# A hybrid encoder layer on one Trainium2 core: last stage joined to the experts' stage, and the conditioning matrix read in three column groups by row parts

## The chip, the core and the metric

The kernel runs on one core of one Trainium2 chip. The metric is the device time of one execution in microseconds, as the median of several executions; lower is better. In the profile PE is TensorE's matmuls and PEld its weight loads, DVE is VectorE, ACT ScalarE, POOL GpSimd and SP SyncE, and L12 is line 12 of the kernel.

## What is computed

One layer for 512 tokens of width 1024, all in float32. First a token mixer (one input projection, gated DeltaNet heads in both directions, neighbourhood attention, an output projection), then a mixture of 32 experts of which each token uses two. A vector c gives six modulation vectors of 1024 through `silu(c) @ w_ada + b_ada`, w_ada being 1024 x 6144. The parts of the reference that the change touches, cut short:

```python
mod = silu(c) @ w_ada + b_ada
h = rmsnorm(x, g_pre_mix) * (1 + scale1) + shift1
proj = h @ w_in
...
y = sum over e of combine[:, e] * (silu(t @ w_gate[e]) * (t @ w_up[e])) @ w_down[e]
out = x1 + gate2 * rmsnorm(y, g_post_ffn)
```

combine has two nonzero weights per token, so y is the weighted sum of two rows that two experts have written.

## The kernel before

`build` (L2069) runs six stages one after the other: project, attend, delta, route, experts, finish. `end_stage` (L163) clears each stage's semaphores and puts a barrier of all engines behind it. Within a stage every engine runs its own program, written out by hand, and they meet only at semaphores.

**project** (L236). SyncE loads cols, an identity and x, and then nineteen items of 2 MB in the order of ITEMS (L210): twelve blocks of w_ada and seven of w_in. Four blocks of w_ada come first, then w_in block 0, and the other eight lie between the later blocks of w_in. They go through a ring of three slots of 4096 columns: item n is issued once item n-3 has been used (`items_done`, L226). A block of w_ada is 512 of its columns, all 1024 rows, so that each piece read from memory is 512 floats:

```python
at = b * 512 if kind == "ada" else IN_AT[b]
src = dram["w_ada" if kind == "ada" else "w_in"][:, at:at + 512]
```

For a block of w_ada, TensorE (`ada`, L362) makes eight products of 32 x 512, one for each 128 rows, in four strips of 32 output partitions beside each other; strip j sums the row parts j and j+4. ScalarE copies the bank (`ada_rows`, L454), TensorE turns it by four transposes (`ada_columns`, L372), and VectorE adds up the four strips and then the bias (`ada_sum`, L532): one such pass a block, twelve in all. The first four blocks give shift and scale of the first norm; only with these can ScalarE make hT from the transposed x (L476), which TensorE transposes (L398) behind block 3.

The projection is 28 tiles of 128 columns, four to a block of w_in, each of 24 matmuls of 128x512 (L381). VectorE casts each tile's weights to a high part (`high_part`, L541 to L546) and GpSimd subtracts it for the low part (L355); the same is done with hT (L570, L573). For tiles 0 to 11 VectorE also computes a convolution of five taps (L592, L595). From tile 20 on it copies the tile out (L641), and behind each of these tiles TensorE sums squares (L429), which VectorE (L649, L651, L653) and ScalarE (L525) turn into norms. TensorE's L429 of tile g waits for L649 of the tile before the last. `ada_before` (L217) says where the later blocks' passes stand: TensorE's behind the first tile of the following block of w_in, VectorE's at the tile with f % 4 == 2.

**route** makes the output projection, norms, router and the lists of tiles. **experts** (L1773) runs over some 46 tiles of 32 rows, for which 32 experts' weights (6 MB each) come through three buffers that SyncE refills (L1805). The last step of a tile is VectorE's copy of y into one of two buffers (L1947). GpSimd waits for it and stores the 128 KB to the DRAM tensor rows (L1891), then waits for that store and frees the buffer.

**finish** (L1953) comes behind the barrier. GpSimd gathers two rows for each token by eight indirect DMAs of 512 KB (L1977). For each of four tiles of 128 tokens, ScalarE multiplies the first by its weight (L2012), VectorE adds the second (L1992), ScalarE squares (L2019), VectorE and ScalarE make the root of the mean (L1997, L1999, L2021), VectorE multiplies by it and by the gate (L2001), GpSimd adds x1 (L1983; VectorE for the last tile, L2005) and SyncE stores (L2030).

Of the kernel before, what the change touches and what calls it, by code (L numbers as in the profile page):

```python
# [131 lines left out]
class Kernel:  # L132
# [84 lines left out]
def ada_before(b):  # L217

    n = ITEMS.index(("in", b))
    m = n  # L220
    while ITEMS[m - 1][0] == "ada" and m > 4:
        m -= 1
    return [a for _, a in ITEMS[m:n]]
# [12 lines left out]
def project(k):  # L236
# [45 lines left out]
    s_abias = k.sem("s_abias")  # L282
# [39 lines left out]
    with nc.Block() as block:  # L322
        @block.sync
        def _(sp):
# [3 lines left out]
            for n, (kind, b) in enumerate(ITEMS):  # L328
                if n >= RING_SLOTS:
                    items_done(sp, k, n - RING_SLOTS + 1)  # L330
                at = b * 512 if kind == "ada" else IN_AT[b]
                src = dram["w_ada" if kind == "ada" else "w_in"][:, at:at + 512]
                sp.dma_start(k.view(RING_AT + (n % RING_SLOTS) * SLOT, KC, 512),
                             src.rearrange("(c p) n -> p c n", p=P)).then_inc(s_slot[n % RING_SLOTS], 16)
# [26 lines left out]
        def _(pe):  # L361
            def ada(a, w):  # L362

                if a >= 2:
                    pe.wait_ge(s_ared, a - 1)
                for c in range(KC):
                    j = c % 4
                    mm = pe.matmul(psA[a % 2][32 * j:32 * (j + 1), :], condpad[:, c, :], w[:, c, :],  # L368
                                   start=(c < 4), stop=(c >= 4))
                mm.then_inc(k.s_ada, 1)  # L370

            def ada_columns(a):  # L372
                pe.wait_ge(s_arow, a + 1)
                for m in range(4):
                    mm = pe.transpose(psA[a % 2][:, m * P:(m + 1) * P], partial[a % 2][:, m * P:(m + 1) * P], ident)
                mm.then_inc(s_acol, 1)

# [10 lines left out]
            for n, (kind, b) in enumerate(ITEMS):  # L388
                w = k.view(RING_AT + (n % RING_SLOTS) * SLOT, KC, 512)
                if kind == "in" and b == 0:  # L390

                    for c in range(KC):
                        if c >= 6:
                            pe.wait_ge(s_hT, c - 5)
                        for t in range(TT):
                            if c == 0:
                                pe.wait_ge(s_xn, t + 1)
                            mm = pe.transpose(k.banks[2 + c % 6][:, t * P:(t + 1) * P],  # L398
                                              x_sb[:, t, c * P:(c + 1) * P], ident)
                        mm.then_inc(s_xT, 1)  # L400
                    pe.wait_ge(s_hT, KC)
                pe.wait_ge(s_slot[n % RING_SLOTS], 16 * (n // RING_SLOTS + 1))
                if kind == "ada":
                    ada(b, w)
                    if 1 <= b < 4:
                        ada_columns(b - 1)
                    if b == 3:
                        ada_columns(b)
                    continue
                for m in range(FC):  # L410
# [20 lines left out]
                    if m == 0:  # L431
                        for a in ada_before(b):
                            ada_columns(a)
# [18 lines left out]
        def _(act):  # L452
            act.wait_ge(k.s_cols, 16)
            def ada_rows(a):  # L454
                act.wait_ge(k.s_ada, a + 1)
                if a >= 2:
                    act.wait_ge(s_acol, a - 1)
                act.activation(partial[a % 2], psA[a % 2][:, :], ACT.Copy).then_inc(s_arow, 1)
# [9 lines left out]
            for a in range(4):  # L468
                ada_rows(a)
# [10 lines left out]
            for f in range(NDN + 1):  # L480
                if f % FC == 0:
                    for a in ada_before(f // FC):
# [22 lines left out]
            for f in range(NDN + FC, NDN + 2 * FC):  # L505
                if f % FC == 0:
                    for a in ada_before(f // FC):
# [10 lines left out]
            for g in range(2 * FC):  # L518
                if g % FC == 0:
                    for a in ada_before((NDN + 2 * FC + g) // FC):  # L520
# [10 lines left out]
        def _(dve):  # L531
            def ada_sum(a):  # L532

                dve.wait_ge(s_acol, a + 1)
                out = k.mod[:, 4 * a:4 * a + 4]
                parts = psA[a % 2][:, :].rearrange("p (m j r) -> p m j r", m=4, r=32)[:, :, :, 0]
                dve.tensor_reduce(out, parts, AX.X, ALU.add).then_inc(s_ared, 1)
                dve.wait_ge(s_ared, a + 1)
                dve.tensor_tensor(out, out, k.col(C_BADA + 4 * a, 4), ALU.add).then_inc(s_abias, 1)
# [20 lines left out]
            for a in range(4):  # L560
                ada_sum(a)
            dve.wait_ge(s_abias, 4)
# [16 lines left out]
            for f in range(NDN):  # L579
                if f % FC == 2:  # L580
                    for a in ada_before(f // FC):
# [32 lines left out]
            for a in ada_before(3):  # L614
# [12 lines left out]
            for a in ada_before(4):  # L627
# [3 lines left out]
            for f in range(NDN + 2 * FC, NT):  # L631
                if f + 3 < NT:
                    high_part(f + 3)
                if f % FC == 2:
                    for a in ada_before(f // FC):
                        ada_sum(a)
                if f == NT - FC:
                    dve.wait_ge(s_acol, 12)
# [1134 lines left out]
def experts(k):  # L1773
# [22 lines left out]
    s_end = k.sem("s_end")  # L1796
    s_free = k.sem("s_free")
    s_router = k.sem("s_router")
# [4 lines left out]
    with nc.Block() as block:  # L1803
        @block.sync
        def _(sp):  # L1805
            load_expert(sp, k, 2, 2, parts=(0, 1))

            for position in range(BUFFERS, NE):
# [5 lines left out]
                load_expert(sp, k, position, j, parts=(2,))  # L1814

        @block.tensor
        def _(pe):
# [61 lines left out]
            for e in range(ROUNDS * BUFFERS, NE):  # L1879
                expert(e, ROUNDS, e % BUFFERS)  # L1880

        @block.gpsimd
        def _(pool):
# [4 lines left out]
            with pool.Fori(0, total) as w:  # L1888
# [8 lines left out]
            pool.sem_inc(s_end, 1)  # L1897

        @block.scalar
        def _(act):  # L1900
            total = tiles_of_all(act)
            act.wait_ge(s_x, 1)
            act.activation(x, psX[:, 0:XQ], ACT.Copy).then_inc(s_xout, 1)
            with act.Fori(0, total) as w:
# [8 lines left out]
                act.activation(x, psX[:, 0:XQ], ACT.Copy).then_inc(s_xout, 1)  # L1913

        @block.vector
        def _(dve):
# [17 lines left out]
            k.rows_and_weights(dve, s_router)  # L1934
# [165 lines left out]
```

## Time and profile before

| | us |
|---|---|
| median of 3 runs | 1149.07 |
| lowest and highest | 1146.99, 1149.96 |
| the profiled execution, its own time | 1141.53 |
| its span, first to last instruction | 1139.6 |

The profiled execution is one more run, a little faster than the three. Stages in its span, by the first and last instructions of each: project up to 246, attend, delta and route up to about 600 (the expert weights begin to load at 517), experts up to 1105, finish from 1106 to 1139.6. Times of a timeline are us from the span's start. A bracket behind a row of a timeline gives how long the engine sat idle before it and what ended that.

### The profile page before, as it was taken

What the parts mean: (1) busy time and instruction counts of PE and PEld (TensorE: products, weight loads), DVE (VectorE), ACT (ScalarE), POOL (GpSimd) and SP (SyncE); (2) the same over time, 40 slices, a digit from 0 to 9 for tenths busy, and PEclk for the clock granted to TensorE, in tenths of its full rate; (3) what the DMA queues carried; (4) which work ended last, traced back from release to release, by engine and by line L of the source; (5) the groups of instructions that cost most, each with busy time, mean ns of one, the idle gap of its engine ahead of it and who ended that gap; (6) DMA issues with size and microseconds to landing.
All of it is one profiled execution on the core that took longest, in us unless ns stands there. A gap on an engine that the chain in (4) does not pass through costs nothing. (4 is left out here: it accounts for less than half of the span.)

```text
span 1139.6 us, 31873 instructions
## 1 busy us (share of the span) xinstructions
PE 927.7 (81%) x13600; PEld 606.3 (53%) x13601; DVE 433.4 (38%) x802; ACT 282.4 (25%) x544; POOL 179.4 (16%) x149
## 2 busy tenths in 40 slices
PE   3599999977799999989966997599898677696930
PEld 0477776554488989984433553254454333353410
DVE  1689923887555564631643111011111101011105
ACT  3222221125622222230221321122222111121203
POOL 0333433232121040000001000000000000000014
PEclk9899999988899999999997998899898988898875
DMA  9845546100410000009157799999999999999945
GB/s 346 291 145 183 191 148 221 57 0 1 80 41 3 4 4 4 4 18 407 58 221 266 270 406 406 408 407 406 405 405 406 408 408 405 407 407 406 405 162 196
DMA packets 88333, 268.32 MB, mean 235 GB/s; under 512 B 13568, under 2 KB 13824, under 8 KB 88000
## 3 DMA queue, kind: packets, MB, share of 16 engines
q1 hardware_dynamic: 80480, 256.86, 58.9%
q0 software_dynamic: 7776, 10.30, 2.7%
q8 instruction: 65, 1.06, 0.4%
q14 instruction: 12, 0.10, 0.0%
HBM read 258.93 MB, written 8.14 MB: 234 GB/s over the span
## 5 line engine op out<-in xcount | busy, mean ns | idle before, releaser
L1842 PE MATMUL bank<-upper 128*32 128x256 f32 x2048 | 139.8, 434 | 60.9 <-DMA upper<-in_w_up 57.7
L381 PE MATMUL bank<-parts 128*128 128x512 f32 x672 | 160.2, 397 | 9.2 <-ACT upper L476 9.2
L381 PEld LDWEIGHTS bank<-parts 128*128 128x128 f32 x672 | 126.3, 190 | 42.3 <-ACT upper L476 9.4
L1842 PEld LDWEIGHTS bank<-upper 128*32 128x32 f32 x2048 | 73.3, 124 | 125.3 <-issue 86.6
L1891 POOL DMA_DIRECT2D rows<-upper x46 | 32.0, 695 | 467.1 <-issue 255.8
L1825 PE MATMUL bank<-upper 128*32 128x256 f32 x1504 | 101.1, 387 | 5.2 <-DVE upper L1931 4.5
L355 POOL TENSOR_TENSOR parts<-upper,parts 128x1024 fp32r<-128x1024 f32 x28 | 70.5, 2520 | 149.6 <-DVE parts L546 149.6
L1907 ACT ACTIVATE upper<-bank 128x128 f32<-128x128 f32 x46 | 12.8, 278 | 309.0 <-PE bank L1842 309.0
L1941 DVE TENSOR_TENSOR upper<-upper,bank 128x128 f32<-128x128 f32 x46 | 13.2, 288 | 180.1 <-ACT upper L1907 180.1
L972 PE MATMUL bank<-upper 64*64 64x64 f32 x2304 | 77.1, 218 | 3.5 <-ACT upper L1149 2.8
L1842 PE MATMUL bank<-lower,upper 128*32 128x256 f32 x896 | 57.1, 412 | 24.1 <-DMA lower<-in_w_up 18.6
L972 PEld LDWEIGHTS bank<-upper 64*64 64x64 f32 x2304 | 72.0, 135 | 4.4 <-ACT upper L1149 3.3
L1859 PE MATMUL bank<-lower,upper 128*32 128x256 f32 x1056 | 71.0, 384 | 0.0
L972 PE MATMUL bank<-lower 64*64 64x64 f32 x2048 | 69.1, 219 | 0.9 <-issue 0.8
L1944 DVE COPY upper<-bank 128x256 f32<-128x256 f32 x46 | 19.6, 425 | 132.0 <-PE bank L1832 132.0
L972 PEld LDWEIGHTS bank<-lower 64*64 64x64 f32 x2048 | 64.5, 135 | 2.7 <-issue 1.7
L1825 PEld LDWEIGHTS bank<-upper 128*32 128x32 f32 x1504 | 44.5, 111 | 36.3 <-DVE upper L1931 4.8
L595 DVE SCALAR_TENSOR_TENSOR upper<-upper 128x512 f32<-128x512 f32 x48 | 60.2, 1255 | 1.7
L1489 PE MATMUL bank<-upper 128*128 128x512 f32 x128 | 57.7, 609 | 2.0 <-PEq L166 2.0
L1907 ACT ACT_TABLE_LOAD x46 | 59.0, 1283 | 0.8
L1842 PEld LDWEIGHTS bank<-lower,upper 128*32 128x32 f32 x896 | 30.5, 119 | 49.9 <-issue 33.0
L368 PE MATMUL bank<-upper 128*32 128x512 f32 x192 | 26.8, 690 | 21.6 <-DMA upper<-in_w_ada 21.6
(293 smaller groups left out, 1092.7 us busy)
## 6 DMA issues: line engine op xcount, KB each, us to landing
lower<-in_w_down SPq DMA_DIRECT2D x22, 2048.0 KB, 25.0
upper<-in_w_up SPq DMA_DIRECT2D x21, 2048.0 KB, 24.6
upper<-in_w_gate SPq DMA_DIRECT2D x21, 2048.0 KB, 23.7
upper<-in_w_ada SPq DMA_DIRECT2D x12, 2048.0 KB, 12.2
lower<-in_w_gate SPq DMA_DIRECT2D x11, 2048.0 KB, 24.2
lower<-in_w_up SPq DMA_DIRECT2D x11, 2048.0 KB, 25.1
upper<-in_w_down SPq DMA_DIRECT2D x10, 2048.0 KB, 24.8
upper<-in_w_in SPq DMA_DIRECT2D x7, 2048.0 KB, 11.9
```

The lines of the kernel that those rows point to most:

```text
L355: pool.tensor_tensor(w_low[f % 4], weights_of(f), w_high[f % 4], ALU.subtract).then_inc(k.s_split, 1)
L368: mm = pe.matmul(psA[a % 2][32 * j:32 * (j + 1), :], condpad[:, c, :], w[:, c, :], start=(c < 4), stop=(c >= 4))
L381: mm = pe.matmul(out, left, right[:, c, :], start=(c == 0 and i == 0), stop=(c == KC - 1 and i == 2))
L595: ins = dve.scalar_tensor_tensor(dst, src[:, t:t + T], w, dst, ALU.mult, ALU.add)
L972: mm = pe.matmul(bank[rows, h * CH:(h + 1) * CH], left[rows, h, :], right(rows, h, d), start=True, stop=True)
L1489: mm = pe.matmul(psY[t % 2][i][:, :], mixT[:, part * FC + c, t * P:(t + 1) * P], w_out[part][:, c, i * 512:(i + 1) * 512], start=(part == ...
L1825: mm = pe.matmul(psX[strip, 0:XQ], sel[:, t, :], h2[:, t, q * XQ:(q + 1) * XQ], start=(t == 0), stop=(t == TT - 1))
L1842: mm = pe.matmul(psGU[strip, 0:2 * HQ], xT[:, c % (XQ // P), c // (XQ // P), :], gate_up[j][:, :, c, q * HQ:(q + 1) * HQ], start=(c == 0), ...
L1859: mm = pe.matmul(psY[strip, 0:XQ], heT[:, c, :], down[j][:, c, q * XQ:(q + 1) * XQ], start=(c == 0), stop=(c == DE // P - 1))
L1891: pool.dma_start(dram["rows"][bass.ds(row, SL), :].rearrange("r (h n) -> h r n", h=NQ), y[:, bass.ds(pool.snap(here, min_val=0, max_val=XQ ...
L1907: act.activation(silu, psGU[:, 0:HQ], ACT.Silu).then_inc(s_silu, 1)
L1944: dve.tensor_copy(xT.rearrange("p a b c -> p (a b c)"), psXT[:, 0:KC * SL]).then_inc(s_xTout, 1)
```

## The change

Two edits. In project, w_ada is taken in three groups of 2048 columns, each in four parts of 256 rows, and ITEMS keeps its order: item a is part a % 4 of group a // 4. A load is still 2 MB, now read in rows of 2048 floats. Each part gives eight products as before, strip j being the columns j*512 to j*512+511, and a group's four parts are summed in one PSUM bank. So there is one copy, one pass of four transposes and one addition (strips plus bias) a group, three in all. Six of x's eight blocks of transposes move ahead of the wait for part 3.

In the last stages, everything of finish moves into the block of experts, and the barrier between them goes; finish is empty, and `end_stage` returns at once where a stage has no semaphores. GpSimd's loop of stores ends one tile sooner; ScalarE issues the last one, and the gathers wait for it alone. VectorE makes eight diagonal matrices of the weights, TensorE makes the weighted sums as diagonal times gathered rows into eight PSUM banks, ScalarE squares from PSUM, VectorE multiplies by the gate from PSUM and at last by the root while adding x1. GpSimd adds nothing any more.

```diff
     def end_stage(self):
+        if not self.local:
+            return
...
-def ada_before(b):
+PARTS = 4
+ADA = 4 * 512
+def groups_before(b):
...
-    return [a for _, a in ITEMS[m:n]]
+    return [a // PARTS for _, a in ITEMS[m:n] if a % PARTS == PARTS - 1 and a >= PARTS]
...
+                if kind == "ada":
+                    at, part = b // PARTS * ADA, b % PARTS * 2 * P
+                    sp.dma_start(k.view(to, 2, ADA),
+                                 dram["w_ada"][part:part + 2 * P, at:at + ADA].rearrange("(c p) n -> p c n", p=P)
...
             def ada(a, w):
-                if a >= 2:
-                    pe.wait_ge(s_ared, a - 1)
-                for c in range(KC):
-                    j = c % 4
-                    mm = pe.matmul(psA[a % 2][32 * j:32 * (j + 1), :], condpad[:, c, :], w[:, c, :],
-                                   start=(c < 4), stop=(c >= 4))
+                g, part = divmod(a, PARTS)
+                if part == 0 and g >= 2:
+                    pe.wait_ge(s_ared, g - 1)
+                for i in range(2):
+                    c = 2 * part + i
+                    for j in range(4):
+                        mm = pe.matmul(psA[g % 2][32 * j:32 * (j + 1), :], condpad[:, c, :], w[:, i, j * 512:(j + 1) * 512],
+                                       start=(c == 0), stop=(c == KC - 1))
...
+                    for c in range(6, KC):
+                        transpose_x(c)
                     pe.wait_ge(s_hT, KC)
+                if kind == "ada" and b == PARTS - 1:
+                    for c in range(6):
+                        transpose_x(c)
                 pe.wait_ge(s_slot[n % RING_SLOTS], 16 * (n // RING_SLOTS + 1))
                 if kind == "ada":
                     ada(b, w)
-                    if 1 <= b < 4:
-                        ada_columns(b - 1)
-                    if b == 3:
-                        ada_columns(b)
+                    if b == PARTS - 1:
+                        ada_columns(0)
...
             def ada_sum(a):
                 dve.wait_ge(s_acol, a + 1)
-                out = k.mod[:, 4 * a:4 * a + 4]
-                parts = psA[a % 2][:, :].rearrange("p (m j r) -> p m j r", m=4, r=32)[:, :, :, 0]
-                dve.tensor_reduce(out, parts, AX.X, ALU.add).then_inc(s_ared, 1)
-                dve.wait_ge(s_ared, a + 1)
-                dve.tensor_tensor(out, out, k.col(C_BADA + 4 * a, 4), ALU.add).then_inc(s_abias, 1)
+                strips = psA[a % 2][:, :].rearrange("p (m j r) -> p j m r", m=4, r=32)[:, :, :, 0]
+                dve.tensor_tensor(k.mod[:, 16 * a:16 * a + 16].rearrange("p (j m) -> p j m", m=4), strips,
+                                  k.col(C_BADA + 16 * a, 16).rearrange("p (j m) -> p j m", m=4),
+                                  ALU.add).then_inc(s_ared, 1)
...
+            pe.wait_ge(s_diag, 2 * TT)
+            for t in range(TT):
+                pe.wait_ge(s_gather[t], 32)
+                for half in range(2):
+                    for i in range(2):
+                        mm = pe.matmul(k.banks[2 * t + half][:, :], diag[:, i, t, :],
+                                       picked[:, i, t, half * 512:(half + 1) * 512], start=(i == 0), stop=(i == 1))
+                    mm.then_inc(s_sum, 1)
...
-            with pool.Fori(0, total) as w:
+            with pool.Fori(0, total - 1) as w:
...
-            pool.sem_inc(s_end, 1)
+            pool.wait_ge(s_weights, 1)
+            pool.wait_ge(s_last, 16)
+            for t in range(TT):
+                for i in range(2):
+                    pool.indirect_dma_start(picked[:, i, t, :], None, dram["rows"][0:ROWS_OUT, :],
...
+            row = act.value_load(k.item_row[0:1, bass.ds(total - 1, 1)], min_val=0, max_val=ROWS_OUT)
+            act.wait_ge(s_yout, total + START)
+            act.wait_ge(s_free, total + START)
+            act.dma_start(dram["rows"][bass.ds(row, SL), :].rearrange("r (h n) -> h r n", h=NQ),
+                          y[:, bass.ds(act.snap(there, min_val=0, max_val=XQ), XQ)]).then_inc(s_last, 16)
+            for t in range(TT):
+                for half in range(2):
+                    act.wait_ge(s_sum, 2 * t + half + 1)
+                    act.activation(junk[:, t, half, :], k.banks[2 * t + half][:, :], ACT.Square,
+                                   accum_out=ss[:, half, t:t + 1]).then_inc(s_sq, 1)
+                act.wait_ge(s_ms, 3 * t + 3)
+                act.activation(rstd[:, t:t + 1], rstd[:, t:t + 1], ACT.Sqrt).then_inc(s_root, 1)
...
+                    dve.tensor_scalar(diag[:, i, t, :], ident, k.weight[i][:, t:t + 1], None, ALU.mult).then_inc(s_diag, 1)
             dve.wait_ge(k.s_spread[3], 16)
...
+                def times_gain(half):
+                    c = slice(half * 512, (half + 1) * 512)
+                    dve.wait_ge(s_sq, 2 * t + half + 1)
+                    dve.tensor_tensor(total_y[:, t, c], k.banks[2 * t + half][:, :], gt2[:, c],
+                                      ALU.mult).then_inc(s_gated, 1)
...
+                dve.scalar_tensor_tensor(total_y[:, t, :], total_y[:, t, :], rstd[:, t:t + 1], x1[:, t, :],
+                                         ALU.mult, ALU.add).then_inc(s_out, 1)
```

Left out: between `times_gain(0)` and `times_gain(1)` VectorE adds the two halves' sums of squares, scales them and takes the reciprocal; SyncE's four stores of the output follow its loads of experts; and a register of ScalarE that is updated once a tile says which y buffer is the last.

## Rows read from the trace of the kernel before

**Rows 1.** The page: GB/s that the DMA engines moved, in 40 equal slices.
```profile
GB/s 346 291 145 183 191 148 221 57 0 1 80 41 3 4 4 4 4 18 407 58 221 266 270 406 406 408 407 406 405 405 406 408 408 405 407 407 406 405 162 196
```

**Rows 2.** Busy time by stretch: PE, PEld, DVE, ACT, POOL; then PEclk, DMA share, GB/s.
```profile
57.00:200.00 143.00, 142.80 (x705) 107.25 (x704) 94.39 (x107) 30.57 (x50) 52.76 (x21) 1.00 0.50 177
700.00:1085.00 385.00, 309.49 (x4585) 161.28 (x4585) 50.08 (x140) 77.80 (x140) 24.10 (x35) 0.90 1.03 407
```

**Rows 3.** Timeline of the start: start us, length, engine, line, operation, [idle before <-releaser].
```profile
31.62 1.92 PE L368 MATMUL bank<-upper 128*32 128x512 f32 x16 [2.90 <-DMA upper<-in_w_ada]
...
37.01 1.29 DVE L546 CAST parts<-upper 128x1024 fp32r<-128x1024 f32 x2 [1.48 <-DMA upper<-in_w_in]
...
47.61 1.65 PE L381 MATMUL bank<-parts 128*128 128x512 f32 x3 [9.19 <-ACT upper L476]
```

**Rows 4.** Busy time by stretch while x and then w_ada load; last number GB/s.
```profile
6.00:10.00 4.00, 0.00 (x0) 0.00 (x0) 0.00 (x0) 0.07 (x1) 0.00 (x0) 1.00 1.02 410
12.00:31.00 19.00, 10.01 (x56) 2.53 (x56) 3.77 (x10) 5.84 (x11) 0.00 (x0) 1.00 1.05 387
```

**Rows 5.** Timeline of TensorE, projection tiles 4 to 7 and one column pass.
```profile
78.53 5.75 PE L381 MATMUL bank<-parts 128*128 128x512 f32 x24
...
84.11 0.60 PE L375 MATMUL bank<-upper 128*128 128x128 f32 x4
...
84.46 16.61 PE L381 MATMUL bank<-parts 128*128 128x512 f32 x72
```

**Rows 6.** Timeline around 200 us: VectorE's chain and TensorE's wait for it.
```profile
196.15 0.69 DVE L546 CAST parts<-upper 128x1024 fp32r<-128x1024 f32 x1 [5.33 <-DMA upper<-in_w_in]
196.76 0.68 DVE L641 COPY upper<-bank 128x512 f32<-128x512 f32 x1
...
203.54 2.35 DVE L539 TENSOR_TENSOR upper<-upper 128x4 f32<-128x4 f32 x1
...
206.10 0.68 DVE L641 COPY upper<-bank 128x512 f32<-128x512 f32 x1
...
207.53 1.69 PE L429 MATMUL bank<-upper 128*128 128x512 f32 x2 [2.75 <-DVE upper L649]
```

**Rows 7.** Busy time by stretch with a low granted clock (columns as in rows 2).
```profile
207.90:211.30 3.40, 3.40 (x14) 0.59 (x16) 2.87 (x1) 0.50 (x1) 0.00 (x0) 0.50 0.02 5
1102.40:1110.00 7.60, 0.00 (x0) 0.00 (x0) 0.00 (x0) 0.00 (x0) 2.64 (x3) 0.50 0.20 53
```

**Rows 8.** Timeline of the tail, from the last tile's y on.
```profile
1098.28 0.42 DVE L1947 COPY upper<-bank 128x256 f32 x1 [0.73 <-PE bank L1859]
1099.43 0.69 POOL L1891 DMA_DIRECT2D rows<-upper  x1 [12.51 <-DVE upper L1947]
1106.75 1.05 POOL L1977 DMA_INDIRECT lower<-rows,upper  x1 [6.63 <-PEq L1972]
...
1113.47 1.15 ACT L2012 ACTIVATE lower<-lower,upper 128x1024 f32<-128x1024 f32 x1 [17.28 <-DMA lower<-rows,upper]
...
1117.31 1.15 ACT L2012 ACTIVATE lower<-lower,upper 128x1024 f32<-128x1024 f32 x1 [2.70 <-DMA lower<-rows,upper]
...
1131.39 0.16 DVE L1999 RECIPROCAL upper<-upper 128x1 f32<-128x1 f32 x1
...
1134.83 1.23 DVE L2005 TENSOR_TENSOR lower<-lower,upper 128x1024 f32<-128x1024 f32 x1
```

**Rows 9.** DMA issues of the tail: size, us from issue to landing.
```profile
out<-lower SPq DMA_DIRECT2D x4, 512.0 KB, 2.6
rows<-upper POOLq DMA_DIRECT2D x1, 128.0 KB, 4.2
```

**Rows 10.** Line L1489 from 540 to 548 us (PE, PEld, clock, DMA), and two shapes of the route stage.
```profile
540.00:548.00 8.00, 8.00 (x20) 3.61 (x19) 1.00 0.68 271
...
L1646 DVE SCALAR_TENSOR_TENSOR upper<-upper 128x1024 f32<-128x1024 f32 x4 | 5.1, 1285 | 1.2 <-ACT upper L1597 1.2
...
L1587 ACT ACTIVATE upper<-bank 128x512 f32<-128x512 f32 x8 | 4.8, 595 | 32.0 <-PE bank L1489 32.0
```

More of the change, by code:

```diff
@@ L481, in _ @@
                 if f % FC == 0:
-                    for a in ada_before(f // FC):
+                    for a in groups_before(f // FC):
                         ada_rows(a)
@@ L580, in _ @@
                 if f % FC == 2:
-                    for a in ada_before(f // FC):
+                    for a in groups_before(f // FC):
                         ada_sum(a)
@@ L613, in _ @@
             high_part(16)
-            for a in ada_before(3):
+            for a in groups_before(3):
                 ada_sum(a)
@@ L626, in _ @@
             high_part(20)
-            for a in ada_before(4):
+            for a in groups_before(4):
                 ada_sum(a)
@@ L1795, in experts @@
     s_down, s_yout, s_store = k.sem("s_down"), k.sem("s_yout"), k.sem("s_store")
-    s_end = k.sem("s_end")
     s_free = k.sem("s_free")
+    s_last = k.sem("s_last")
+    s_weights = k.sem("s_weights")
+    s_diag = k.sem("s_diag")
+    s_gather = [k.sem(f"s_gather{t}") for t in range(TT)]
+    s_sum = k.sem("s_sum")
+    s_sq = k.sem("s_sq")
+    s_gated = k.sem("s_gated")
+    s_ms = k.sem("s_ms")
+    s_root = k.sem("s_root")
+    s_out = k.sem("s_out")
+    s_stored = k.sem("s_stored")
+    x1, gt2 = k.view(M_X1, TT, D), k.view(M_GT2, D)
+    picked, total_y = k.view(0, 2, TT, D), k.view(2 * TT * D, TT, D)
+    junk = k.view(4 * SLOT, TT, 2, 512)
+    diag = k.view(5 * SLOT, 2, TT, P)
+    ss, rstd = k.misc(2, TT), k.misc(TT)
     s_router = k.sem("s_router")
@@ L1901, in _ @@
             total = tiles_of_all(act)
+            there = act.alloc_register("y_last")
+            act.reg_mov(there, XQ)
             act.wait_ge(s_x, 1)
@@ L1975, in _ @@
             for t in range(TT):
                 for i in range(2):
-                    pool.indirect_dma_start(picked[:, i, t, :], None, dram["rows"][0:ROWS_OUT, :],
-                                            bass.IndirectOffsetOnAxis(ap=k.row[i][:, t:t + 1], axis=0)
-                                            ).then_inc(s_gather[t], 16)
-            for t in range(TT - 1):
-                pool.wait_ge(s_scaled, t + 1)
-                pool.tensor_tensor(total[:, t, :], total[:, t, :], x1[:, t, :], ALU.add).then_inc(s_out, 1)
@@ L2035, in layout, with finish @@
+def finish(k):
+    pass
 def layout(i):
```

151 lines of the change are left out of this document (53 added, 98 removed).

## The prediction

> **What bounds the kernel now.** I read the profile's slices first: the transfer rate is uneven through the first half and then flat at 405 to 408 GB/s nearly to the end [rows 1], so there is not one bound but several. The table by stretch confirms the two main ones [rows 2]: from 57 to 200 us TensorE is busy 142.80 of 143.00 us with the DMA engines half used, so the input projection is bound by TensorE; from 700 to 1085 us the DMA share is 1.03 at 407 GB/s, so the experts are bound by their weights. Nothing in between waits for a fixed time. What the first stage gives back therefore moves every later stage, the start of the expert loads too, by the same amount. The tail after the last tile is a serial chain and gives back in full.
>
> The sum is made against the profiled execution: 1141.53 us, span 1139.60. It ran 7.5 us below the median shown (1149.07). I carry the difference over to that median.
>
> **Start, before the first projection.** The early transfers stand in one queue: the fourth conditioning block's matmuls wait for their load until 31.62, and 5.39 us later, at 37.01, the first cast of weights has waited for w_in [rows 3]; 2.097 MB at 387 GB/s are 5.42 us. TensorE starts its products at 47.61, released by ScalarE's eighth h tile [rows 3], which hangs on that cast, as VectorE splits h only behind it. So the time of the start is the sum of the loads, not TensorE's. The change leaves their bytes alone but reads 8 KB rows instead of 2 KB pieces. The trace has no 8 KB row. Pieces of 2 KB go at 387 GB/s, x with its 4 KB rows at 410 [rows 4], the experts with 4 KB rows at 407 [rows 2]. Bounds for 8 KB: 387 (no gain) and 410 (2.097 MB in 5.11 us, 0.31 gained each). I take the nearest row, 407: 5.15 us instead of 5.42, some 0.25 saved, four loads, **1.0 us**. The moved transposes (24 of 32 ahead of block 3's load) fill a wait; the three removed column passes, copies and reductions lay in waits too. The new first chain (block 3's matmuls, 1.92, then a copy, four transposes and one add) ends before w_in is there, as it did: cost 0, hidden by that load. If the cover were gone, those 1.92 us and what follows would stand on the path.
>
> **Projection to 177 us.** TensorE-bound, so each column pass that goes counts. Tile 4 with the pass behind it took 84.46 - 78.53 = 5.93 us; the 72 matmuls of the three tiles after it 16.61, or 5.54 each [rows 5]. A pass costs 0.4. Blocks 4, 5 and 6 lose theirs (block 7's place keeps the group's pass): 3 x 0.4 = **1.2 us**. The conditioning matmuls keep their number, shape and strips (8 per block before and after, four strips beside each other), so 0. VectorE's two small operations a block have slack there, with TensorE never waiting for them [rows 2]. The bound below is 0.35 a pass, from its start to the next tile's (84.11 to 84.46), above 0.60, its busy time [rows 5].
>
> **Projection after 177 us.** Here one mechanism is worth more than the work removed. Ahead of 206.10 VectorE meets two block sums. The add of the first, four elements wide, takes 2.35 us from 203.54 on, beside GpSimd's subtraction; the next copy starts only at 206.10, and TensorE waits 2.75 us for the result at 207.53 [rows 6]. Its clock then stands at 0.50 from 207.9 to 211.3 [rows 7]: 3.4 us of work at 1.2 instead of 2.4 GHz, 1.7 us lost. With three groups nothing is summed at this place. The copy, which reads a PSUM bank and took 0.68 at 196.76 [rows 6], beside GpSimd too, comes at 203.4, the result at 204.1, when TensorE is just through with tile 23 (207.53 - 2.75). Gains: 2.75 + 1.7. The last w_in load, which comes behind two conditioning blocks and is waited for 5.33 us at 196.15 [rows 6], gives 2 x 0.25 more; the two passes saved ahead of it vanish in this very wait, so I cost them at nothing. That makes tile 24 start 4.95 earlier. Then ScalarE's copy of the last group, queued behind its square roots, holds the columns back by about 0.4, and VectorE's last two block sums shrink to one add. I take **4.8 us** at the end of the stage; bounds 2.5 (a new wait of TensorE for VectorE keeps most of the gap or the clock dip) and 5.3.
>
> **Tail.** Before: y is written at 1098.70, GpSimd issues its store at 1099.43, which lands 4.2 us later [rows 9]; then come semaphore clearing and barrier, and the first gather at 1106.75; the first pair of rows is there at 1113.47, 6.72 later [rows 8]. After: ScalarE issues the last store at once. SyncE's stores of 512 KB landed in 2.6 us [rows 9], for four times the bytes; 4.2 is the upper bound, 2.0 I take as the lower. With 0.2 for the issue and 2.4, landing is at 1101.3. GpSimd's resumption: between nothing and the 0.73 that it took from y to its store (1098.70 to 1099.43) [rows 8]; I take 0.5, first gather 1101.8, first pair 1108.5. The eight gathers keep their queue and are GpSimd's only work; ScalarE has nothing but the tail behind the store, and VectorE builds the eight diagonal tiles of 128 x 128 in the 9.8 us from y to the first pair.
> TensorE now makes 16 products of 512 columns, 32 instructions. From 540 to 548 us TensorE took 20 such instructions in 8.00 us [rows 10], 0.40; with the few transposes between I take 0.42, so 13.6 us for 32 at full clock and 27.2 at half. The clock is at 0.50 from 1102.4 on, TensorE being idle [rows 7]. The recovery at 207.9 had 3.4 us of work at half clock [rows 7], so I take 13.6 + 1.7 + 0.25 to fill = 15.6: last sum at 1124.1. The second pair is there 3.8 us after the first [rows 8], while its predecessor keeps TensorE 5 us, and even at 3.8 a pair the fourth comes at 1120.0, when TensorE wants it at 1120.3; so TensorE, not the gathers, paces this. VectorE needs 0.7 + 0.5 + 0.7 + 1.29 = 3.2 a token tile, just below 3.4. Behind the last sum: Square 0.60 [rows 10] and its accumulator 0.2, three small operations at 0.16 [rows 8] with gaps 0.55, the second half's gain 0.7 (as the copy of the same tile shape from PSUM [rows 6]), last addition 1.29 [rows 10], gaps 0.2 = 3.5, so 1127.6 against 1136.06 before [rows 8]: **8.45 us**. The final store and end stay at 3.5. GpSimd has no additions there any more, so VectorE's last operation, with both inputs in SBUF, is costed as alone.
> One rule speaks against a term. The Trainium skill's page DMA: Bandwidth & Descriptors, section Anatomy of one DMA, fits a transfer that GpSimd issues with 2.0 us plus bytes over 436 GB/s; by it the old store of 128 KB took 2.3 us, moving it to ScalarE gains nothing but issue, and this term would be 1.9 us smaller. The row has 4.2, and the row decides.
>
> **Sum:** 1.0 + 1.2 + 4.8 + 8.45 = 15.5 us with rounding. 1141.5 - 15.5 = 1126.0 for an execution like the profiled one; from the median, 1149.07 - 15.5 = **1133.6**.
>
> **Rivals.** (a) TensorE's clock never rises in the tail: if the products of a token tile are done before the next pair, each burst starts at half clock, 27.2 instead of 15.3 us, 11.9 lost, gain 3.6: 1145.5. For it: nothing but gaps of gather waits could lie between the bursts. Against: pairs come 3.8 us apart at worst, and at half clock a tile's products take 6.8, so no gap can form before the clock is up. The Trainium skill's page TensorE: Matmul & The Clock Gate, section HAM oscillation, describes a kernel where every burst behind a DMA wait starts cold; by it the time would be the one just given. The one clock drop that this prediction quotes followed an idle stretch of TensorE of 2.75 us [rows 6, 7], and token tiles that wait for nothing leave none. 8%.
> (b) The first stage's gain is swallowed before the experts, by a load or VectorE: only the tail is left, 1149.07 - 8.45 = 1140.6. Against: [rows 2]. 9%.
> (c) Slower than before: the 8 KB rows load badly, since only 256 pieces instead of 1024 feed 16 queues. Six loads lie on the path (four at the start, two ahead of the last w_in). Without their gain the change has 14.0 us to lose, so this decides from 2.33 us a load, 7.75 instead of 5.42, or 271 GB/s. At half rate each costs 5.4 more: 32.4 - 14.0 = 18.4 slower, 1167.5. Against: the rate rises from 2 to 4 KB rows [rows 4]. 4%.
> My case has the remaining 79%.
>
> **Range.** Upper bounds of the terms: no load gain 1.5, pass 0.2, last projection 2.0, store 1.8, rarely together: about 4 less gain, 1138; the runs shown scatter by 1.5 each way, and (b) is taken in: 1141. Lower: 0.8 + 0.5 + 1.5 more, with scatter 1129. What can be told from no change is 0.3%, 3.4 us: faster means under 1145.6. (c) with what lies between is 4% slower; half of (a) and 1% of failure to act are 5% same; 91% faster.
>
> **What would show it.** Right: conditioning loads about 5.2 us apart; TensorE's products start near 46.6; no wait of TensorE for VectorE's L649 operation near 200 us and clock 1.00 there; the projection ends about 7 us earlier; first gather about 5 us after the last tile; 32 products in 15 to 16 us with the clock up after some 3.4 us; the experts at 407 GB/s as before. Wrong: loads no faster than 5.4, a new wait at the last w_in, clock 0.50 through the tail, a store of ScalarE that lands after 4 us, or a gather that TensorE waits for between token tiles.

## The result, and the profile after

| | before | after |
|---|---|---|
| median, us | 1148.03 (4 runs, 1146.43 to 1149.96) | 1133.72 (4 runs, 1132.98 to 1135.89) |
| span of the profiled execution | 1139.6 | 1134.3 |
| projection's end (first matmul of attend) | 246.84 | 239.59 |
| from there to the last y | 851.9 | 859.8 |
| last y to the end | 40.9 | 34.9 |

The time is 0.9879 of before, 95% interval 0.986 to 0.9899: 14.3 us less, where 15.5 were forecast. The two profiled executions are only 5.3 apart, and the table shows why: 7.25 gained in the projection and 6.0 in the tail, while the work between them, which the change leaves alone, took 8.0 longer. That loss needs an explanation of its own, below.

**Start and stages.** Busy time by stretch of the kernel after (PE, PEld, DVE, ACT, POOL, then clock, DMA share, GB/s):

```profile
57.00:200.00 143.00, 143.00 (x697) 107.33 (x696) 96.24 (x101) 28.90 (x47) 52.02 (x21) 1.00 0.47 177
700.00:1085.00 385.00, 309.56 (x4585) 162.20 (x4585) 50.20 (x141) 77.80 (x140) 24.11 (x35) 0.90 1.03 407
12.00:29.00 17.00, 11.26 (x67) 3.82 (x68) 3.09 (x6) 4.20 (x8) 0.00 (x0) 1.00 1.01 423
...
1110.70:1115.60 4.90, 4.90 (x6) 2.16 (x7) 0.32 (x1) 0.69 (x2) 2.50 (x3) 0.50 0.96 341
...
1116.20:1127.00 10.80, 10.80 (x26) 4.56 (x24) 8.08 (x17) 5.91 (x16) 0.00 (x0) 1.00 0.44 178
```

The first two rows are the bounds of [rows 2] again: TensorE full in the projection, the experts at 407 GB/s. The third answers to the second of [rows 4]: 423 GB/s with 8 KB rows, where 2 KB pieces gave 387. The last two are the sums of the tail, at half clock and at full. The timeline of the start, kernel after:

```profile
20.05 3.64 PE L381 MATMUL bank<-upper 128*32 128x512 f32 x16 [1.23 <-DMA upper<-in_w_ada]
23.75 0.38 SPq L343 DMA_DIRECT2D upper<-in_w_in  x1
...
25.02 1.92 PE L381 MATMUL bank<-upper 128*32 128x512 f32 x16 [1.33 <-DMA upper<-in_w_ada]
...
30.00 1.92 PE L381 MATMUL bank<-upper 128*32 128x512 f32 x16 [0.29 <-DMA upper<-in_w_ada]
...
36.27 1.29 DVE L560 CAST parts<-upper 128x1024 fp32r<-128x1024 f32 x2 [2.55 <-DMA upper<-in_w_in]
37.05 5.19 POOL L366 TENSOR_TENSOR parts<-upper,parts 128x1024 fp32r<-128x1024 f32 x2 [35.95 <-DVE parts L560]
37.48 5.04 DVE L583 CAST parts<-upper 128x512 fp32r<-128x512 f32 x2
...
46.85 1.22 PE L404 MATMUL bank<-parts 128*128 128x512 f32 x2 [10.95 <-ACT upper L491]
```

Parts come 4.98 apart and the fourth chain of conditioning matmuls stands at 30.00 instead of 31.62, but w_in is there only 0.74 earlier than in [rows 3] (36.27 against 37.01), and the products start 0.76 earlier. The load of w_in is issued at 23.75, just when the second chain has freed its slot; the experiments come back to this. Between w_in and the products lie two casts of 5.04 us together, beside GpSimd's subtractions of 5.19. The same view around 200 us:

```profile
193.26 0.69 DVE L560 CAST parts<-upper 128x1024 fp32r<-128x1024 f32 x1 [4.24 <-DMA upper<-in_w_in]
...
200.45 0.68 DVE L654 COPY upper<-bank 128x512 f32<-128x512 f32 x1
200.61 2.37 POOL L366 TENSOR_TENSOR parts<-upper,parts 128x1024 fp32r<-128x1024 f32 x1 [4.20 <-DVE parts L560]
...
201.88 1.10 PE L445 MATMUL bank<-upper 128*128 128x512 f32 x2
202.91 3.64 PE L381 MATMUL bank<-upper 128*32 128x512 f32 x32
```

No sum stands ahead of the copy, L445 has no wait in brackets where L429 in [rows 6] had 2.75, and the granted clock is 1.00 from 204 to 211.3. The last w_in is still waited for, 4.24 us by VectorE. The tail, as the chain that ended last shows it (start, length, what it was):

```profile
1099.64 3.49 DMA rows<-upper
...
1103.18 0.85 issue
1104.03 1.05 POOL lower L1942
...
1105.38 5.18 DMA lower<-rows,upper
1110.57 0.14 issue
1110.70 16.63 PE bank L1919 x32
...
1127.36 0.70 ACT upper L1974 x2
...
1129.32 1.28 DVE lower L2038
```

The chain is now store, gather, TensorE, and a short end. The last y is written at 1099.42; in the kernel before the first gather came 8.05 us after y [rows 8], now 4.61.

### The profile page after: what moved, and what is told of

Its sections match the earlier page's. It is cut to its first block and busy times, and to the rows that moved or that the text cites. A ratio compares the mean times of both kernels' runs of the same rounds, so it can differ in the third digit from the quotient of the medians.

```text
span 1134.3 us, 31813 instructions
## 1 busy us (share of the span) xinstructions
PE 944.1 (83%) x13596; PEld 616.0 (54%) x13597; DVE 426.0 (38%) x796; ACT 274.2 (24%) x540; POOL 169.0 (15%) x145
## 5 line engine op out<-in xcount | busy, mean ns | idle before, releaser
L1502 PE MATMUL bank<-upper 128*128 128x512 f32 x128 | 60.5, 633 | 2.1 <-PEq L168 2.1
L1875 PEld LDWEIGHTS bank<-lower,upper 128*32 128x32 f32 x896 | 31.3, 121 | 50.8 <-issue 34.9
L2003 DVE TENSOR_TENSOR upper<-upper 128x128 f32 x46 | 13.5, 293 | 82.9 <-issue 82.9
## 6 DMA issues: line engine op xcount, KB each, us to landing
upper<-in_w_gate SPq DMA_DIRECT2D x21, 2048.0 KB, 23.8
```

Source lines behind the costliest of these rows:

```text
L1502: mm = pe.matmul(psY[t % 2][i][:, :], mixT[:, part * FC + c, t * P:(t + 1) * P], w_out[part][:, c, i * 512:(i + 1) * 512], start=(part == ...
L1875: mm = pe.matmul(psGU[strip, 0:2 * HQ], xT[:, c % (XQ // P), c // (XQ // P), :], gate_up[j][:, :, c, q * HQ:(q + 1) * HQ], start=(c == 0), ...
L2003: dve.tensor_tensor(sel, places, place, ALU.is_equal).then_inc(s_sel, 1)
```

## The experiments

A ratio below is the time over that of the kernel before, run beside it on the same chip, with its 95% interval in brackets.

**Each half alone.** One kernel has only the edit of the conditioning matrix, the other only the joined tail; together their diffs are the change's.

```diff
 e1: before + groups, parts and 8 KB rows in project; experts and finish as before
 e2: before + experts and finish of after; project as before
```

> Kernel before with the conditioning groups alone. The sum's theory: the projection ends about 7 us earlier (before 246.8, in the changed kernel 239.6 for the next stage's first matmul) and all of it reaches the end: about 1148.0 - 7 = 1141. The rival (what the first stage gives back is swallowed before the experts, as the two profiled executions taken alone suggest, in which the last tile's y came at 1098.70 and 1099.42): within 1 us of before, about 1147.5, with the projection still 7 us shorter.

> Kernel before with the joined last stage alone. From y to VectorE's last operation it should take 31.2 us as in the changed kernel, instead of 37.4: 6.2 us less, about 1141.8. If the first stage's gain is swallowed, this kernel alone must hold all of the measured 14.3: about 1134. If the sum of the prediction was right in this term: 8.45 less, 1139.6.

The conditioning alone: 0.9919 (0.9893 to 0.9945), 1136.06 us beside 1145.54 of before; the projection ends at 238.05, and y to the end is 40.5. The tail alone: 0.9938 (0.9913 to 0.9962), 1138.70; the projection ends at 246.44, and y to the end is 35.6. So 9.3 and 7.1 us, whose sum, 16.4, agrees with the 14.3 of both within the intervals. The first stage's gain does reach the end, and the tail's is real by itself: neither interval holds 1.

**Row length.** The kernel after, with each part stored as four strips and read by two transfers of 1 MB in pieces of 2 KB; the products and sums are the same.

```diff
-sp.dma_start(k.view(to, 2, ADA), w_ada[part:part + 2 * P, at:at + ADA] ...)
+for c in range(2):
+    sp.dma_start(k.view(to, 4, 2, 512)[:, :, c, :], w_ada[part + c * P:part + (c + 1) * P, ...] ...)
```

> The changed kernel with the same parts of w_ada, but laid out so that each transfer is again in pieces of 2 KB (two transfers of 1 MB a part). If the length of the rows makes the loads faster: four loads of 5.4 instead of 5.0 us at the start, so TensorE's products start 1 to 1.6 us later, and another 0.5 to 1 us is lost at the last load of w_in: 1.5 to 2.5 us slower than the changed kernel. If not: no difference in the times between the conditioning blocks.

Busy time by stretch of this kernel:

```profile
12.00:29.00 17.00, 8.20 (x48) 1.69 (x48) 3.09 (x6) 4.18 (x8) 0.00 (x0) 0.93 1.05 387
```

387 GB/s are back. Products start at 47.74, the projection ends at 242.08, 2.5 later than in the first profile of after, and 3.4 and 2.3 later than in the two others. So row length is worth some 2.5 of the stage's 7.25, and grouping the other 4.8. That is read from traces: the time, 0.9919 (0.9891 to 0.9947), can't be told from that of after. The edit also doubles the number of transfers, which this run doesn't separate from the length of the rows.

**The sums at 200 us, taken away and put back.** The kernel before, with the two block sums of tile 22 moved behind L649; and the kernel after, with two reductions and two additions of the old sizes put there, whose results nobody reads.

```diff
 e4 (before):
-                if f % FC == 2:
+                if f % FC == 2 and f != 22:
...
+                if f == 22:
+                    for a in ada_before(f // FC):
+                        ada_sum(a)
 e11 (after), ahead of the copy of tile 22:
+                if f == 22:
+                    for i in range(2):
+                        dve.tensor_reduce(spare[:, 2 * i, :], 16 columns of the bias, AX.X, ALU.add)
+                        dve.tensor_tensor(spare[:, 2 * i + 1, :], 4 columns, 4 columns, ALU.add)
```

> Kernel before, with the two block sums that stood ahead of the copy of tile 22 put behind the operation that TensorE waits for. The theory: TensorE's wait of 2.75 us at 207.5 and the dip of its clock vanish, but VectorE's own chain keeps the 2.8 us, so that it bounds the last three tiles: projection's end about 2 us earlier, about 1146. If the wait alone was the price: 4.4 us earlier, 1143.6. If VectorE's chain bounded all along: 0.

Timeline of e4:

```profile
205.44 1.17 DVE L539 TENSOR_TENSOR upper<-upper 128x4 f32<-128x4 f32 x1
...
218.45 1.15 PE L375 MATMUL bank<-upper 128*128 128x128 f32 x8 [1.78 <-ACT upper L458]
```

Moving them: TensorE's wait and the clock's drop are gone (clock 1.00 from 204 to 211.3), but the projection ends at 245.19, only 1.65 earlier than in before's profile and 1.25 earlier than in e2's, which has the same first stage. The time, 0.9993 (0.9973 to 1.0014), shows no difference, nor could it show one so small. The sums now delay the reciprocal behind them (one addition still took 1.17), and TensorE meets a new wait, for ScalarE's copy, of 1.78.

> The kernel after, with two pairs of small VectorE operations (a reduction of 16 numbers a row into 4, and an addition of 4) put back where the kernel before had its first two block sums, between the parts of the conditioning matrix near 200 us; their results are not read. Theory: an addition falls beside GpSimd's subtraction and takes about 2.35 us as it did before, TensorE then waits some 2 to 2.75 us for the vector's conversion and its clock dips after that, and the projection ends up to 4.4 us later, near 243 to 244 us. Rival: what was gained at the projection's end is the smaller number of tensors and loads, not these sums; then no wait for VectorE appears and the end stays at 238.5 to 240 us.

Timeline of this kernel, in which L446 is L445 of after:

```profile
199.73 0.16 DVE L655 TENSOR_TENSOR upper<-upper 128x4 f32<-128x4 f32 x1
...
199.82 2.38 POOL L367 TENSOR_TENSOR parts<-upper,parts 128x1024 fp32r<-128x1024 f32 x1 [4.20 <-DVE parts L561]
199.88 2.33 DVE L655 TENSOR_TENSOR upper<-upper 128x4 f32<-128x4 f32 x1
202.13 0.68 DVE L660 COPY upper<-bank 128x512 f32<-128x512 f32 x1
...
203.55 1.77 PE L446 MATMUL bank<-upper 128*128 128x512 f32 x2 [2.47 <-DVE upper L668]
```

This is [rows 6] over again: an addition of four elements takes 2.33 us, begins just behind GpSimd's subtraction and ends with it (202.20 and 202.21); the next copy starts then, and TensorE waits 2.47. The three small operations ahead of the subtraction took 0.16 to 0.17. The next 32 conditioning matmuls take 4.61 us instead of 3.64, the pair ahead of them 1.77 instead of 1.10: 1.6 lost to the clock. The projection ends at 242.36, against 238.7 to 239.7 in three profiles of the kernel after (239.59, 238.71, 239.74): 2.6 to 3.7 later. From the first product to that end it takes 196.34 us, against 192.3 to 193.1 in the seven other profiled executions with this first stage: 3.2 to 4.1 more. In the time, 0.9919 (0.9894 to 0.9943) beside 0.9893 (0.9876 to 0.991) of after, this is the right direction and no more. The Trainium skill, page SBUF — State Buffer, section SBUF: two separate sides, says that a VectorE operation with two inputs in SBUF, or in a mode that uses two ports, and one of GpSimd take turns at a shared port pair, for a whole instruction each; by that rule the addition waits for the subtraction, and the trace agrees: the two end 0.01 us apart. VectorE's operation L662, which reads a PSUM bank, was not held: in the kernel after it took 0.68 us at 201.05, in the midst of the subtraction from 200.61 on. The two casts at 37.48 there, 5.04 us beside 5.19 of GpSimd, where one alone takes 0.41, were held likewise, though each has one input.

**The last store and the sums of the tail.** Three edits to the kernel after: GpSimd issues the last store as before (e5); TensorE is kept busy from y to the first pair by 13 products that nobody reads (e6); the weighted sums go back to ScalarE and VectorE, with GpSimd adding x1 for three tiles, in the joined stage (e7). The kernel after ran beside them (e8).

```diff
 e5: -            with pool.Fori(0, total - 1) as w:
     +            with pool.Fori(0, total) as w:
     (and ScalarE's dma_start, s_last and its wait are removed)
 e6: +            for _ in range(13):
     +                pe.matmul(k.banks[7][:, :], ident, x1[:, 0, 0:512], start=True, stop=True)
 e7: -                        mm = pe.matmul(k.banks[2 * t + half][:, :], diag[:, i, t, :], picked[...] ...)
     +                    act.activation(total_y[:, t, :], picked[:, 0, t, :], ACT.Copy, scale=weight0)
     +                    dve.scalar_tensor_tensor(total_y[:, t, :], picked[:, 1, t, :], weight1, total_y[:, t, :] ...)
```

> The changed kernel, the last store again issued by GpSimd, still without a barrier. In the profile of the changed kernel ScalarE's store takes 3.5 us from its trigger and GpSimd 0.85 more until the first gather, 4.61 from y. Before, GpSimd's issue came 0.73 after y and landed 4.2 after that. Theory now: the store's path by ScalarE gains little, y to first gather becomes 5.3 to 5.8 us, so 0.7 to 1.2 slower, which the time itself will hardly tell; the prediction's sum would have it 1.9 to 2.5 slower.

The chain that ended last of e5:

```profile
1096.88 4.29 DMA rows<-upper
...
1101.37 0.85 issue
1102.22 1.05 POOL lower L1941
```

y stands at 1096.15, so the first gather comes 6.07 us after it, against 4.61 with ScalarE: 1.46 better by ScalarE, 0.8 of it the transfer (4.29 against 3.49), the rest the issue and the loop's last steps. The barrier's going gave more: 8.05 before, 6.07 here. The transfer stays the largest piece, and 0.85 us of resumption follow either way. Only about 0.5 of the 1.46 reached the end in this profile: y to the end is 35.45, against 34.9 to 35.1, as the first pair of rows came 6.46 us behind the first gather instead of 6.67 and the sums took 15.94 instead of 16.62. The time, 0.9848 (0.9828 to 0.9868) beside 0.9874 (0.9847 to 0.9902) of after, shows no loss; so small a one is below what the runs can tell. The Trainium skill, page DMA: Bandwidth & Descriptors, section Anatomy of one DMA, gives 2.0 us plus bytes over 436 GB/s for GpSimd's transfers, by estimate 2.3 for this one; GpSimd's 4.29 here and 4.2 in [rows 9] are above it, so the measured times decide.

> The changed kernel, with thirteen products of 512 columns by TensorE behind the last tile that nothing reads (they are overwritten), so that it is busy until about 1110. Theory: its clock stays at 1.00 while the rows are fetched, the 32 products of the sums take 13.7 instead of 16.6 us, and the end comes 2.6 to 2.9 us earlier. Rival (the gathers pace the tail): the products then wait between token tiles and less than 1 us is gained.

Timeline of e6:

```profile
1098.96 11.43 PE L1915 MATMUL bank<-upper 128*128 128x512 f32 x26
1111.00 14.17 PE L1921 MATMUL bank<-lower,upper 128*128 128x512 f32 x32 [0.61 <-DMA lower<-rows,upper]
```

The sums take 14.17 us instead of 16.62, and y to the end 32.5 instead of 34.9: a cold start of the clock costs 2.5 us here. The time, 0.9859 (0.9831 to 0.9887), is not separable from after's 0.9874.

> The changed kernel without barrier and with ScalarE's store, but the sums made as before by ScalarE, VectorE and GpSimd. Theory: y to first gather 4.6 us as in the changed kernel; from first pair to the last operation 22.6 us as before, instead of 19.9: 2.7 us slower than the changed kernel. If TensorE's cold start cancels what its sums bring: no difference.

> The changed kernel unchanged. It gives the time in the same call as the three others and a second profile. Theory: TensorE's granted clock in the first 19 us of the route stage differs from one execution to the next and not with the kernel, so that this stretch, 24.1 us in the first profile of this kernel, comes out between 18.9 and 24, while the projection ends within 1.5 us of 239.6 and the tail from y to the end is 34.9 within 1 us.

Timeline of e7:

```profile
1106.72 1.28 DVE L2026 SCALAR_TENSOR_TENSOR lower<-lower,upper 128x1024 f32<-128x1024 f32 x1 [12.37 <-ACT lower L1973]
...
1114.07 3.31 POOL L1943 TENSOR_TENSOR lower<-lower,upper 128x1024 f32<-128x1024 f32 x1 [5.26 <-DVE lower L2035]
...
1115.72 2.76 DVE L2035 SCALAR_TENSOR_TENSOR lower<-lower,upper 128x1024 f32<-128x1024 f32 x1 [0.27 <-ACT upper L1982]
```

y to the end is 37.05, against 34.9 and 35.06 with TensorE's sums: of the tail's 6 us, about 2 are TensorE's and about 4 come from the joining, ScalarE's store among it. VectorE's operation on 128x1024 takes 2.76 once GpSimd adds beside it, where the first line and its own last one took 1.28; GpSimd's addition takes 3.31 there and 2.34 at its shortest. The time is 0.9891 (0.9867 to 0.9915), again too close to call alone.

**A version that adds two repairs.** The kernel after with e6's products, and with the second cast of weights, hence GpSimd's second subtraction, moved behind the casts of h; beside it the kernel after a third time (e10).

```diff
-            for f in range(2):
-                high_part(f)
+            high_part(0)
...
-            for f in range(2, 4):
+            for f in range(1, 4):
                 high_part(f)
```

> The kernel after with two edits: 13 unread 512-column products keep TensorE at work while the last store and the first gather run, and GpSimd's second subtraction of the input's split is moved behind the conversion of the hidden vector. In the traces TensorE's first products wait for VectorE's cast of the hidden vector, which two conversions of 5.04 us hold up beside GpSimd's subtractions. Theory: without the second one ahead the products start about 2.6 us earlier (about 44 us in place of 46 to 46.9), the projection ends about 2.6 earlier (about 237 us in place of 239.6), and from y to the end it takes about 32.4 us in place of 34.9: about 5 us faster than the kernel after run beside it. Rival: the loads, not the start, set the projection's end, so that the products start earlier and TensorE then waits for parts; then only the tail's 2.5 us are gained.

> The kernel after once more, unchanged, to stand beside the other two kernels of this call: 1131 to 1134 us, with products from 46 to 47 us, the projection's end at 238.5 to 239.7 and 34.9 us from y to the end. What differs between its profiled execution and the two earlier ones should lie in the routing stage between 500 and 535 us (19 or 24 us for it), where the clock comes out differently.

The kernel after came out as in its first profile: products from 46.65, the projection's end at 239.74, 34.9 us from y to the end. Timeline of e9:

```profile
20.01 1.93 PE L381 MATMUL bank<-upper 128*32 128x512 f32 x16 [1.41 <-DMA upper<-in_w_ada]
21.99 0.38 SPq L343 DMA_DIRECT2D upper<-in_w_in  x1
...
35.34 0.69 DVE L560 CAST parts<-upper 128x1024 fp32r<-128x1024 f32 x1 [0.39 <-DMA upper<-in_w_in]
35.95 2.91 DVE L582 CAST parts<-upper 128x512 fp32r<-128x512 f32 x2
36.12 2.45 POOL L366 TENSOR_TENSOR parts<-upper,parts 128x1024 fp32r<-128x1024 f32 x1 [35.03 <-DVE parts L560]
...
43.20 1.22 PE L404 MATMUL bank<-parts 128*128 128x512 f32 x2 [6.05 <-ACT upper L491]
```

The two casts take 2.91 instead of 5.04 and one cast of weights fewer (0.6) stands ahead: 2.7 us. The products start at 43.20 and the projection ends at 236.85, 1.9 to 2.9 earlier than in the three profiles of after; TensorE waits for no part in between. y to the end is 32.3.

Not all of this is the edit's: w_in was there 0.9 us earlier than in the first profile of after. The second chain of conditioning matmuls took 1.93 us here and 3.64 there, and its end lets SyncE issue that load, at 21.99 here and 23.75 there. The nine profiled executions with 8 KB rows fall into two groups by it. Four had 3.64, the load issued at 23.6 to 23.8, the first cast at 35.9 to 36.3; five had some 1.92, 21.8 to 22.1, and 35.2 to 35.5. The kernel after was in the first group twice and once in the second (e8), whose projection ended 0.9 to 1.0 earlier. What makes that chain take one time or the other isn't shown; the granted clock reads 1.00 for both. Beside e8, its like, e9 starts the products 2.9 earlier and ends the stage 1.9 earlier: the first 96 matmuls, which begin at half clock, took 24.79 us instead of 23.84. The median of e9 is 1127.95 (1124.33 to 1130.20) beside 1132.49 (1131.93 to 1132.85) of after; the ratios are 0.9862 (0.9842 to 0.9882) and 0.9893 (0.9876 to 0.991), whose intervals touch. The traces show both gains; the times, some 4.5 us apart, agree with them but prove them only loosely.

**The 8 us in between.** From the projection's end to the last y, thirteen profiled executions of all these kernels took 851.9 (before) to 860.0 us (e6), the kernel after 859.8, 852.4 and 856.5. One place is plain to see, the first loads of the experts' stage beside the output projection. Busy time by stretch over the same 70 matmuls, first before:

```profile
509.82:528.80 18.98, 18.93 (x70) 10.21 (x71) 3.71 (x7) 4.29 (x7) 4.94 (x4) 1.00 0.96 363
```

the kernel after, as profiled first:

```profile
507.14:531.18 24.04, 23.99 (x70) 12.41 (x71) 3.71 (x7) 4.29 (x7) 4.93 (x4) 0.79 0.97 374
```

and the same kernel, second and third execution:

```profile
501.84:520.82 18.98, 18.93 (x70) 10.21 (x71) 3.71 (x7) 4.29 (x7) 4.94 (x4) 1.00 0.95 362
```

```profile
504.34:528.37 24.03, 23.99 (x70) 12.54 (x71) 3.71 (x7) 4.29 (x7) 4.93 (x4) 0.79 0.97 372
```

The same work takes 19.0 us at granted clock 1.00 or 24.0 at 0.79, in one and the same kernel; e4, a kernel with the old tail and old loads, had 0.86 over 505 to 530 us. But a stretch that ends at 528.8 flatters before, as the next row of before shows, and TensorE has been idle just ahead of these matmuls, for the same 2.0 us in all of them:

```profile
528.80:540.00 11.20, 11.20 (x23) 4.75 (x22) 0.00 (x0) 0.69 (x2) 0.00 (x0) 0.85 1.02 410
```

```profile
509.87 3.67 PE L1489 MATMUL bank<-upper 128*128 128x512 f32 x8 [2.04 <-PEq L166]
```

```profile
507.19 5.37 PE L1502 MATMUL bank<-upper 128*128 128x512 f32 x8 [2.05 <-PEq L168]
```

In the kernel after (the last line) and in e10 the clock fell to 0.50 less than 2 us after TensorE had resumed, came back and fell again, some 10 us at half clock together. In before (the line above it) and in e8 it fell too, but once, 19 us after the resumption and for less than 4 us. So whole stages have to be compared, each from its first matmul to the next one's first:

| us | before | after | e8 | e10 |
|---|---|---|---|---|
| attend and delta | 263.0 | 267.6 | 263.2 | 264.6 |
| route | 97.1 | 100.5 | 97.1 | 100.5 |
| experts, to the last y | 491.7 | 491.7 | 492.1 | 491.4 |

Of the 8.0 us between the first two, 3.4 lie in route, which is about what some 10 us at half clock cost over 3.4 us of it; 4.6 lie in attend and delta, and none in the experts. What makes the clock come out one way or the other, and what costs the 4.6, stays open. The three executions of after differ by up to 7.4 among themselves, so nothing here speaks for the change as the cause.

## Why the prediction came out as it did

**What bounds the kernel** held: TensorE fills 143.00 of 143.00 us of the projection, the experts load at 407 GB/s, and a gain in the first stage arrives at the end (e1: 9.3 us by time, 8.8 at the projection's end).

**Start (1.0 forecast):** 0.76, 1.51 and 0.96 in three profiles of after. The terms were off, though, and that the sum came out is in part luck. A load gained 0.4, not 0.25, as 8 KB rows go at 423 GB/s, above the bound of 410 that I had set; and the row behind that bound was not x alone, as the same 6 to 10 us show 420 GB/s in the kernel after and 408 in e3, with x unchanged. In the first profile w_in then gave some of it back (6.27 us after the fourth part, 5.39 before). So the start is not only the sum of the loads, as I had it: when w_in is there also hangs on how soon TensorE's second chain frees the slot.

**Products of the projection (1.2 + 4.8 forecast, 6.0):** from their start to the stage's end 199.23 before, 192.74, 192.61 and 193.09 after: 6.1 to 6.6. The step on the four-element addition was right by its mechanism, and e11 shows it by putting it back: 2.47 of wait and 1.6 of clock, where 2.75 and 1.7 were forecast, 2.6 to 3.7 at the end of the stage for the 4.4 at tile 24. e4 shows that moving the sums behind TensorE's operation brings 1.3 to 1.7 of that, not the whole.

**Tail (8.45 forecast, 6.0 measured):** this is the mis-sized term, by 2.5 us, in two of its parts. y to the first gather was put at 3.1 and took 4.61: the store landed after 3.49, near the upper bound of 4.2 and not at 2.4, and GpSimd resumed after 0.85, not 0.5. I had leaned on SyncE's stores at 2.6 [rows 9]; the row for the same 128 KB, though issued by another engine, was the nearer one. The sums were put at 15.6 and took 16.62: the clock came up after 4.9 to 5.5 us of work, not 3.4, half of the difference being lost. First gather to first pair (6.67 against 6.72), the last chain (3.3 against 3.5) and the final store (3.7 against 3.5) were as worked out. The rest of the sums' miss is their rate: at full clock, in e6, the 32 took 14.17 and not 13.6. The prediction did not agree with itself here: its sign of being right, a first gather about 5 us after the last tile, was nearer than the 3.1 of its sum.

**The rivals.** (a) fell: one cold start, then 1.00 through the other token tiles. (Its loss of 11.9 was reckoned from 15.3, where the sum has 15.6; by that it is 11.6.) (b) fell with e1. (c) fell with the parts 4.98 us apart. The sum over the parts, 7.3 and 6.0, is 13.3; the medians say 14.3, with an interval of some 2.3 each way. So that the forecast of 1133.6 stands so close to 1133.72 is luck: the tail was 2.5 too large, the median of before came out 1.0 lower than the one it was laid on, and the rest is scatter. The remark that the profiled execution ran 7.5 below the median was the right one to make; its stretch after the projection, 851.9 us, is the shortest of thirteen.

## What to carry to other kernels

Before counting the work that an edit removes, look for the instruction of a few elements that takes microseconds: here its neighbour on GpSimd was the cost, and a queue of work stood behind it. Price a transfer on a serial path by its own size and destination, and add what the waiting engine needs to resume. Where two profiled executions are compared, cut them into stretches first, and trust only those that the change touches; here the untouched one moved by more than either gain.

## What was not expected of the hardware

Rows of 8 KB loaded at 423 GB/s (419 and 420 in two other profiles), those of 2 KB at 387 in every one. After TensorE's idle stretch in the tail its clock stayed at 1.2 GHz for 4.9 us of work, where the drop near 208 us had lasted 3.4. Over the same 70 matmuls, behind the same 2.0 us of idleness, TensorE was granted 0.79 or 1.00 from one execution to the next. And a store of 128 KB from SBUF to DRAM took 3.5 us by ScalarE and 4.3 by GpSimd, while 512 KB by SyncE landed in 2.6. Sixteen matmuls of conditioning, the second such chain, took 3.64 us in some executions of one kernel and 1.92 in others.
